# The first three weight tiles of a decoder layer on 8 cores: contraction in two halves, and one weight split moved ahead of the middle norm

**Profiler page.** One profiled execution on the slowest core, in us unless ns is written; L12 is line 12 of the kernel. 1 busy time (PEld: TensorE's weight loads), 2 busy tenths in 40 slices (PEclk: granted clock), 3 DMA queues, 4 the chain that ended last, 5 costly groups with the idle time before them and its releaser, 6 DMA issues.

```text
span 633.4 us, 13692 instructions; the slowest of 8 cores (627.0 to 633.4 us)
## 1 busy us (share of the span) xinstructions
PE 605.3 (96%) x5601; PEld 576.4 (91%) x5601; DVE 466.4 (74%) x798; ACT 370.9 (59%) x623; POOL 115.4 (18%) x181
## 2 busy tenths in 40 slices
PE   2999999999999999999999889999999999999994
PEld 2989999898998989999997668999999999999994
DVE  4887896969698695978587754877778777865432
ACT  4777555566755547484588664765655565554430
POOL 0070010101001010101013100233333333211122
PEclk9999999999999999999999999999999999999997
DMA  8923202121220212018894754746655565557601
GB/s 238 293 63 117 85 16 84 66 85 67 71 80 1 85 68 86 0 65 227 270 303 155 198 150 135 238 143 189 196 173 189 175 187 180 179 179 241 176 30 67
DMA packets 34535, 87.88 MB, mean 139 GB/s; under 512 B 8356, under 2 KB 12836, under 8 KB 33448
## 3 DMA queue, kind: packets, MB, share of 16 engines
q1 hardware_dynamic: 34328, 86.99, 44.5%
q10 hardware_dynamic: 144, 0.01, 0.0%
HBM read 77.45 MB, written 9.54 MB: 137 GB/s over the span
## 4 chain that ended last, share of the span: by engine, by line
PE 90%; DMA 3%; ACT 2%; issue 2%; DVE 1%; POOL 1%; POOLq 0%; SPq 0%; DVEq 0%; ACTq 0%
PE ps L1447 28%; PE ps L1449 27%; PE ps L1448 27%; DMA w_raw<-in_w 3%; PE ps L1654 2%; PE ps L1539 2%; PE ps L1628 2%; PE ps L1562 1%; DVE wv_lo L919 1%; PE ps L1662 1%; PE ps L1458 0%; ACT h_hi L658 0%; PE ps L1673 0%; ACT sq_first L665 0%; ACT xc L616 0%
## 5 line engine op out<-in xcount | busy, mean ns | idle before, releaser
L1447 PE MATMUL ps<-h_hi,w_hi 128*128 128x256 f32 (+1 forms) x512 | 145.6, 284 | 11.9 <-DVE w_lo L1075 11.9
L1447 PE MATMUL ps<-h_hi,s_hi 128*128 128x262 f32 (+1 forms) x512 | 146.6, 286 | 0.8 <-DVE ffr L1290 0.8
L1449 PE MATMUL ps<-h_hi,s_lo 128*128 128x262 f32 (+1 forms) x512 | 145.4, 284 | 0.0
L1448 PE MATMUL ps<-h_lo,s_hi 128*128 128x262 f32 (+1 forms) x512 | 145.3, 284 | 0.0
L1449 PE MATMUL ps<-h_hi,w_lo 128*128 128x256 f32 (+1 forms) x512 | 145.0, 283 | 0.0
L1448 PE MATMUL ps<-h_lo,w_hi 128*128 128x256 f32 (+1 forms) x512 | 144.6, 282 | 0.0
L923 DVE TENSOR_TENSOR s_lo<-w_raw,s_hi 128x1024 fp32r<-128x1024 f32 x88 | 108.0, 1231 | 22.5 <-ACT s_hi L559 22.4
L559 ACT ACTIVATE s_hi<-w_raw 128x1024 fp32r<-128x1024 f32 x88 | 92.1, 1050 | 31.8 <-PE ps L1449 24.0
L1447 PEld LDWEIGHTS ps<-h_hi,w_hi 128*128 128x128 f32 x512 | 97.6, 191 | 11.9 <-DVE w_lo L1075 11.9
L1447 PEld LDWEIGHTS ps<-h_hi,s_hi 128*128 128x128 f32 x512 | 96.8, 189 | 1.9 <-DVE ffr L1290 1.0
L1448 PEld LDWEIGHTS ps<-h_lo,w_hi 128*128 128x128 f32 x512 | 98.0, 191 | 0.0
(11 more groups left out here) (235 smaller groups left out, 1172.1 us busy)
## 6 DMA issues: line engine op xcount, KB each, us to landing
w_raw<-in_w SPq DMA_DIRECT2D x96, 512.0 KB, 4.1
xh<-in_x_past SPq DMA_DIRECT2D x6, 1024.0 KB, 5.3
keys_of_window<-rot SPq DMA_DIRECT2D x7, 512.0 KB, 3.1
values_of_window<-vst SPq DMA_DIRECT2D x14, 256.0 KB, 2.9
kf<-keys_of_window SPq DMA_DIRECT2D x5, 512.0 KB, 9.3
w_raw<-in_w SPq DMA_DIRECT2D x8, 256.0 KB, 4.7
rope<-in_rope_past SPq DMA_DIRECT2D x7, 256.0 KB, 3.6
ks<-in_cache_k SPq DMA_DIRECT2D x4, 448.0 KB, 7.6
```

Source lines behind the costliest of these rows:

```text
L1447: e.matmul(out, st_hi, mv_hi, start=first, stop=False)
L1448: e.matmul(out, st_hi, mv_lo, start=False, stop=False)
L1449: return e.matmul(out, st_lo, mv_hi, start=False, stop=last)
```

**Starting point.**

| | before |
|---|---|
| time, median of 3 runs (lowest to highest) | 635.71 us (634.37 to 636.45) |
| time of the profiled execution | 635.15 us |
| its span, slowest core (fastest core) | 633.4 us (627.0 us) |
| granted TensorE clock, die 0, die 1 | 0.995, 0.995 |
| TensorE busy (share of the span) | 605.3 us (96%) |
| TensorE weight load busy | 576.4 us (91%) |
| VectorE busy | 466.4 us (74%) |
| ScalarE busy | 370.9 us (59%) |
| GpSimd busy | 115.4 us (18%) |
| 16 DMA engines, mean rate | 139 GB/s |

**Task.**

```python
h = rmsnorm(x, p['g_mix'])
z = h @ p['w_in']                                    # D_MODEL = 1024, split into x_a, g_a, q, k, v
xa, ga, q, k, v = jnp.split(z, ...)
xa_c = causal_dwconv(concat(conv_a_hist, xa), ...)   # width 4
hs = rg_lru(xa_c, lru_h0, ...)                       # gated linear recurrence over the rows
ya = hs * gelu(ga)
yb = attend(partial_rope(q), partial_rope(k), v)     # 8 heads, three dilated windows, reach 2048
x = x + concat[ya, yb] @ p['w_out']
h = rmsnorm(x, p['g_ffn'])                           # the middle norm
uf = h @ p['w_ffn_gate']                             # D_FF = 3072
x = x + (gelu(causal_dwconv(uf_ext, ...)) * (h @ p['w_ffn_up'])) @ p['w_ffn_down']
y = rmsnorm(x, g_final)
```

**Modification.** The vectors of the norm gains are now the first transfer of the queue on SyncE (they were on the queue of ScalarE). Behind them come the first half of the contraction of x (slices 0 to 3), the first halves of weight tiles 0, 1 and 2, then the second half of x and the second halves of the three tiles; the tiles 3 to 6 follow whole. ScalarE and VectorE split in this order, with the squares of each half of x behind the half's splits on ScalarE. TensorE runs the first halves of tiles 0, 1 and 2 into three banks of PSUM, and then their second halves. The product with ones for the first norm stands ahead of tile 4 (it was ahead of tile 3). Waits on `w0_lo` count from tile 3 on. In the feed-forward part the split of the tile of `ahead(AT_GU + 1)` stands ahead of the root and the reciprocal of the middle norm on both engines; it was behind them.

```diff
--- before.py
+++ after.py
@@ -84,7 +84,7 @@
 N_DOWN = KD * G_DOWN
 AT_OUT, AT_GU, AT_DOWN = N_OWN, N_OWN + N_OUT, N_OWN + N_OUT + N_GU
 STREAM = AT_DOWN + N_DOWN
-RAW, RAW0, SPLIT = 4, 7, 5
+RAW, RAW0, SPLIT, EARLY, MS0_T = 4, 7, 5, 3, 4
 START = 1
 EARLY_SPLITS = (2, 4, 6)
 SWAP = [i + 8 if i < 8 else i - 8 if i < 16 else i for i in range(32)]
@@ -237,7 +237,8 @@
         ga_loaded, late_loaded = sem("gate_weights_loaded"), sem("late_par_loaded")
         w0_loaded = [sem(f"w0_loaded{i}") for i in range(RAW0)]
         w0_hi, w0_lo, xa_scaled, tabled = sem("w0_hi"), sem("w0_lo"), sem("xa_scaled"), sem("tabled")
-        w00_loaded, w00_hi, w00_lo = sem("w00_loaded"), sem("w00_hi"), sem("w00_lo")
+        w00_hi, w00_lo = sem("w00_hi"), sem("w00_lo")
+        w00_loaded = [sem(f"w00_loaded{i}") for i in range(2 * EARLY)]
         zeroed, gw_zeroed, gw_hi_done, gw_lo_done, sp_step = (sem(x) for x in ("zeroed", "gw_zeroed", "gw_hi_done", "gw_lo_done", "sp_step"))
         squared, summed, ms_done, root_done, rstd_done, normed, hi_done, lo_done = (
             sem(x) for x in ("squared", "summed", "ms_done", "root_done", "rstd_done", "normed", "hi_done", "lo_done"))
@@ -357,10 +358,10 @@
                 e.dma_start(rope[c % 2][:, :, 0:cols(c)], a["rope_own"] if c == LAST else a["rope_past"][c]).then_inc(rope_loaded[c % 2], 16)
 
             def load_w0(t):
-                if t == RAW0:
-                    e.wait_ge(w00_lo, 2)
-                elif t > RAW0:
-                    e.wait_ge(w0_lo, t - RAW0)
+                if RAW0 <= t < RAW0 + EARLY:
+                    e.wait_ge(w00_lo, EARLY + t - RAW0 + 1)
+                elif t >= RAW0:
+                    e.wait_ge(w0_lo, t - RAW0 - EARLY + 1)
                 e.dma_start(w_raw0[t % RAW0][:], a["w0"][t]).then_inc(w0_loaded[t % RAW0], 16)
 
             def load_s(n):
@@ -373,10 +374,12 @@
                     e.wait_ge(s_lo_done, n - RAW + 1)
                 e.dma_start(w_raw[n % RAW][HD * i:HD * i + HD], a["w"][n, HD * i:HD * i + HD]).then_inc(s_loaded[n % RAW], 16)
 
-            e.dma_start(xh[:, khalf(0)], a["x_past"][0, :, khalf(0)]).then_inc(x0_loaded[0], 16)
-            e.dma_start(w_raw0[0][:], a["w0"][0]).then_inc(w00_loaded, 16)
-            e.dma_start(xh[:, khalf(1)], a["x_past"][0, :, khalf(1)]).then_inc(x0_loaded[1], 16)
-            for t in range(1, RAW0):
+            e.dma_start(gains[:], a["gains"]).then_inc(gains_loaded, 16)
+            for h in range(2):
+                e.dma_start(xh[:, khalf(h)], a["x_past"][0, :, khalf(h)]).then_inc(x0_loaded[h], 16)
+                for t in range(EARLY):
+                    e.dma_start(w_raw0[t][:, khalf(h)], a["w0"][t, :, khalf(h)]).then_inc(w00_loaded[EARLY * h + t], 16)
+            for t in range(EARLY, RAW0):
                 load_w0(t)
             e.dma_start(lru_v[:], a["lru_v"]).then_inc(lru_loaded, 16)
             e.wait_ge(gw_zeroed, 1)
@@ -530,7 +533,7 @@
             def split_h(c):
 
                 if c == 1:
-                    e.wait_ge(w0_lo, 3 * JT - 1)
+                    e.wait_ge(w0_lo, 3 * JT - EARLY)
                 elif c < LAST:
                     e.wait_ge(summed, 3 * c)
                 for k in range(KD):
@@ -541,7 +544,7 @@
                         e.activation(h_hi[c % 2][:, k, 0:C], xh[:, k], ACT.Copy, scale=gains[:, 0, k:k + 1]).then_inc(hi_done, 1)
 
             def split_w0(t):
-                e.wait_ge(w0_loaded[t % RAW0], 16 * (t // RAW0) + (16 if t % RAW0 else 0))
+                e.wait_ge(w0_loaded[t % RAW0], 16 * (t // RAW0) + (16 if t % RAW0 >= EARLY else 0))
                 dst = (*w_hi, wv_hi)[t // JT][:, :, t % JT * P:t % JT * P + P]
                 e.activation(dst, w_raw0[t % RAW0][:], ACT.Copy).then_inc(w0_hi, 1)
 
@@ -647,23 +650,20 @@
                     e.activation(dst, src, ACT.Copy).then_inc(v_out, 1)
 
 
-            e.dma_start(gains[:], a["gains"]).then_inc(gains_loaded, 16)
             e.wait_ge(eps_set, 1)
             e.activation(rstd[0][:, 0:1], eps[:, 0:1], ACT.Sqrt)
 
             e.wait_ge(gains_loaded, 16)
-            for i in range(4):
-                e.wait_ge(x0_loaded[i // 2], 16)
-                for k in (2 * i, 2 * i + 1):
+            for h in range(2):
+                e.wait_ge(x0_loaded[h], 16)
+                for k in range(KD // 2 * h, KD // 2 * h + KD // 2):
                     e.activation(h_hi[0][:, k, 0:C], xh[:, k], ACT.Copy, scale=gains[:, 0, k:k + 1]).then_inc(hi0_done, 1)
-                if i < 2:
-                    e.wait_ge(w00_loaded, 16)
-                    e.activation(w_hi[0][:, khalf(i), 0:P], w_raw0[0][:, khalf(i)], ACT.Copy).then_inc(w00_hi, 1)
-            split_w0(1)
-            split_w0(2)
-            for i in range(4):
-                e.activation(sq_first[:, 2 * i:2 * i + 2], xh[:, 2 * i:2 * i + 2], ACT.Square).then_inc(sq0_done, 1)
-            for t in range(3, 3 * JT):
+                for t in range(EARLY):
+                    e.wait_ge(w00_loaded[EARLY * h + t], 16)
+                    e.activation(w_hi[0][:, khalf(h), t * P:t * P + P], w_raw0[t][:, khalf(h)], ACT.Copy).then_inc(w00_hi, 1)
+                for i in (2 * h, 2 * h + 1):
+                    e.activation(sq_first[:, 2 * i:2 * i + 2], xh[:, 2 * i:2 * i + 2], ACT.Square).then_inc(sq0_done, 1)
+            for t in range(EARLY, 3 * JT):
                 split_w0(t)
                 if t == 5:
                     root(0)
@@ -830,6 +830,7 @@
                     after_out(d - 1)
             ahead(AT_GU)
             after_out(KD - 1)
+            ahead(AT_GU + 1)
             e.wait_ge(ms2_done, 1)
             e.activation(rstd2[:], ps[:, 4, 0:W], ACT.Sqrt, bias=eps[:, 0:1]).then_inc(root2_done, 1)
             for f in range(FT + 1):
@@ -837,7 +838,8 @@
                     ahead(AT_GU + 2 * f)
                     gate_gelu(f - 1)
                 if f < FT:
-                    ahead(AT_GU + 2 * f + 1)
+                    if f:
+                        ahead(AT_GU + 2 * f + 1)
                     gate_tap(f)
                 if f:
                     split_ff(f - 1)
@@ -913,7 +915,7 @@
                 e.tensor_tensor(h_lo[LAST % 2][:], xT[:], h_hi[LAST % 2][:].bitcast(F32), ALU.subtract).then_inc(lo_done, 1)
 
             def split_w0(t):
-                e.wait_ge(w0_hi, t)
+                e.wait_ge(w0_hi, t - EARLY + 1)
                 at_ = slice(t % JT * P, t % JT * P + P)
                 hi, lo = ((w_hi[0], w_lo[0]), (w_hi[1], w_lo[1]), (wv_hi, wv_lo))[t // JT]
                 e.tensor_tensor(lo[:, :, at_], w_raw0[t % RAW0][:], hi[:, :, at_].bitcast(F32), ALU.subtract).then_inc(w0_lo, 1)
@@ -1065,16 +1067,15 @@
             e.memset(h_car[:], 0.0).then_inc(zeroed, 1)
 
             e.wait_ge(gains_loaded, 16)
-            for k in range(KD):
-                e.wait_ge(hi0_done, k + 1)
-                e.scalar_tensor_tensor(out=h_lo[0][:, k, 0:C], in0=xh[:, k], scalar=gains[:, 0, k:k + 1],
-                                       in1=h_hi[0][:, k, 0:C].bitcast(F32), op0=ALU.mult, op1=ALU.subtract).then_inc(lo0_done, 1)
-                if k in (1, 3):
-                    at_ = khalf(k // 2)
-                    e.wait_ge(w00_hi, k // 2 + 1)
-                    e.tensor_tensor(w_lo[0][:, at_, 0:P], w_raw0[0][:, at_], w_hi[0][:, at_, 0:P].bitcast(F32), ALU.subtract).then_inc(w00_lo, 1)
-            split_w0(1)
-            split_w0(2)
+            for h in range(2):
+                for k in range(KD // 2 * h, KD // 2 * h + KD // 2):
+                    e.wait_ge(hi0_done, k + 1)
+                    e.scalar_tensor_tensor(out=h_lo[0][:, k, 0:C], in0=xh[:, k], scalar=gains[:, 0, k:k + 1],
+                                           in1=h_hi[0][:, k, 0:C].bitcast(F32), op0=ALU.mult, op1=ALU.subtract).then_inc(lo0_done, 1)
+                for t in range(EARLY):
+                    at_ = slice(t * P, t * P + P)
+                    e.wait_ge(w00_hi, EARLY * h + t + 1)
+                    e.tensor_tensor(w_lo[0][:, khalf(h), at_], w_raw0[t][:, khalf(h)], w_hi[0][:, khalf(h), at_].bitcast(F32), ALU.subtract).then_inc(w00_lo, 1)
             for i in range(1, 4):
                 e.wait_ge(sq0_done, i + 1)
                 if i > 1:
@@ -1462,12 +1465,11 @@
 
                 hi, lo, n = h_hi[c % 2], h_lo[c % 2], cols(c)
                 wh, wl = w_hi[first // JT], w_lo[first // JT]
-                for j in range(JT):
+                for j in range(EARLY if c == 0 and first == 0 else 0, JT):
                     t = first + j
                     if c == 0:
-                        if t:
-                            e.wait_ge(w0_lo, t)
-                        if t == 3:
+                        e.wait_ge(w0_lo, t - EARLY + 1)
+                        if t == MS0_T:
                             mean_square(0)
                         if t == 7:
                             e.wait_ge(root_done, 1)
@@ -1482,9 +1484,6 @@
                         e.wait_ge(roped if j < 2 else raw_out, 2 * c)
```

(12 more changed lines are left out.)

**Effect.** New time over old: 1.0041, so close to no change.

The kernel with the change took 638.12 us (median; 637.08 to 640.65), the kernel before, on the same chip, 635.59 us (632.99 to 637.46): ratio 1.0041 with a 95% interval of 1.0030 to 1.0053. The change made the kernel slower by 0.41%, 2.6 us; the forecast was 635.2 us and no change, with 636.6 us as its upper end.

What follows compares the result with a forecast made beforehand. The prediction took TensorE, busy for 96% of the span, as the bound. Sum: 635.7 - 0.3 (opening) - 0.2 (middle norm) = 635.2 us, 8 in 10 between 633.5 and 636.6 us; faster 0.16, within 0.3% 0.79, slower 0.05.

Steps and rivals of the forecast that it cites:

- the bytes ahead of the twelfth tile are the same, so the end of the stage stays: Opening: the values wait for the twelfth tile behind a full queue, so only 0.3 us of the 0.9 us is kept.
- such pieces could cost up to 1 us: Opening transfers: half tiles mean smaller pieces, which could delay the whole queue by up to 1 us; slower had chance 0.05.
- the chain to the values: Opening: the twelfth tile's chain runs over a transfer from 18.93 to 30.4 us and ends with three rests at 37.9 us.
- TensorE starts 0.9 us earlier: Start of the kernel: with a smaller first transfer TensorE should start near 11.0 us, 0.9 us earlier.
- A head start becomes a wait at the values: Before the values: most of the 0.9 us turns into a longer wait, 1.7 us in place of 0.8 us.
- The middle norm: Split moved into ScalarE's 3.06 us gap: can return at most TensorE's 0.8 us wait, counted as 0.2 us.
- The gelu chain: Feed-forward behind the middle norm: this chain stays, so only 0.2 us of at most 0.8 us was counted.

**Why the prediction was wrong.**

**The cause of the slower time.** The change has two parts with opposite signs. The moved split at the middle norm, alone, made the kernel faster by 0.24% (ratio 0.9976, interval 0.9959 to 0.9993). The new order of the first three tiles costs more than that: with both parts the kernel was slower by 0.41%, so this part costs about 0.65%, some 4.1 us, if the two add up; no kernel had it alone. Its loss is seen in the opening, as a mean of the 8 cores: the ninth weight tile landed at 30.4 in place of 29.0 us and the twelfth at 35.0 in place of 33.7 us, the value products, which wait for the split of the twelfth, started at 38.3 in place of 36.8 us, and block 1, the second block of rows, at 53.5 in place of 51.3 us. Behind the opening nothing of these 2.2 us is won back: block 1 to attention takes 283.9 us in both.

**The step that failed: the bytes ahead of the twelfth tile are the same, so the end of the stage stays.** The bytes were the same (but for the small vectors of the gains) and they landed later: the third tile was complete at 15.6 in place of 14.0 us, the seventh at 22.5 in place of 21.2 us, the twelfth at 35.0 in place of 33.7 us. From 7 to 11 us the DMA engines were busy nearly all the time in both (a share of 0.84 to 1.10 in windows of 2 us, as the profile counts it), and moved less: 287 and 355 GB/s a core from 7 to 9 and from 9 to 11 us before, 251 and 254 GB/s after. In these 4 us a 2 KB piece of the half tiles took 129 ns on its engine in the mean, a 4 KB piece of the whole tiles 196 ns, so 4 KB in two pieces took 258 ns. With 1.5 MB of such tiles, 24 pieces of 4 KB for each of 16 engines, the estimate is 24 x 62 ns = 1.5 us, about what the third tile lost (1.6 us); with the half transfers alone in the old kernel it lost 0.9 us, where a 2 KB piece took 111 ns and the same estimate gives 24 x 26 ns = 0.6 us. There, though, the seventh and the twelfth tile came only 0.2 us later than in the old kernel, so the size of the pieces alone doesn't explain the 1.3 us at the end; what else does is open. That such pieces could cost up to 1 us stood in the prediction as an argument, and was left out of the sum. The Trainium skill, "DMA: Bandwidth & Descriptors", section "Rules for kernel authors", asks for at least 1 MiB in a transfer where the bandwidth counts. The direction agrees here: going from 512 KB to 256 KB for three tiles, in the old order, cost 0.26% (ratio 1.0026, interval 1.0011 to 1.0041).

A second limit moved with it. The prediction let the chain to the values run over a transfer that it took for the twelfth tile's; it is the ninth tile's, and behind it come splits in a row on ScalarE and VectorE. The change also puts the product with ones for the first norm behind one more tile, and ScalarE's root came at 25.5 in place of 22.1 us. So ScalarE, which had been idle for 2.0 us between the splits of the seventh and the twelfth tile, was idle for 0.4 us, and on four cores for none. With the product with ones put back the root was at 22.2 us and the values started at 37.8 us, still 1.0 us late, with ScalarE waiting for the transfers: the late transfers are the larger part, and the late root hides behind them.

**TensorE starts 0.9 us earlier: not so.** The first product came at 10.8 us in the mean, before at 10.4 us. The forecast was made from one core, the slowest; there the start did move from 11.9 to 9.9 us, while core 0 went from 9.0 to 11.2 us. From the landing of the first half of x to the first product it took 3.1 us, as the forecast had it, but before it had taken 3.4 us in the mean and 4.0 us on the slowest core, from which the gain was read. And that first half of x, which the old order had also as the first of its queue, landed at 7.7 in place of 7.0 us. The vectors of the gains, moved ahead because ScalarE was held by them, had landed only 0.2 us behind x on every core, so there were no more than 0.2 us to win. With the gains back on the other queue and all else as in the change, the first product was at 9.9 us and the kernel slower by 0.27% (interval 0.09% to 0.45%); the 0.14% between the two is within their intervals.

**A head start becomes a wait at the values: right, but its price was missed.** The pause ahead of the values grew from 0.7 to 1.7 us in the mean. It was counted as free, as time that TensorE would have spent waiting anyhow. On two of the 8 cores, which paused 2.4 and 2.5 us there, the granted clock then fell to 0.50 for part of the value products, and the stretch up to the gate products took 13.2 in place of 11.7 us. (The pauses are counted from product to product.) With the gains on ScalarE's queue, where TensorE was through with the eight tiles earlier and waited longer, four cores paused 2.4 to 2.8 us and all four paid 13.2 us; the others paused 1.3 to 1.6 us and took 11.7 to 11.9 us. So the head start was not free: in the mean of the cores this stretch took 12.6 in place of 11.7 us. A pause of 2.1 to 2.8 us didn't always bring the clock down: on one core of the changed kernel with 8 more waits 2.4 us passed without it.

**The middle norm: right in place and sign, too small.** The forecast let 0.2 us of the 0.8 us count. It measured 1.1 us, from 135.81 to 134.72 us between the middle norm and the last stage, on every core and in every kernel that has it. TensorE's wait of 0.8 us for the first feed-forward products went altogether, and 0.3 us came beside it. The gelu chain, which the forecast let keep most of it, did not.

**Attention, which the forecast took as untouched.** In the profile after it was 3.0 us longer than before. Over all kernels with the new order of products it took 52.5 to 55.2 us (mean 53.5), over those with the old order 52.0 to 52.6 us (mean 52.2). This is about 1.3 us, as large as the term of the middle norm. One of the changed kernels, with 52.5 us, lies within the old ones, and the cause stays open. Of the 3.0 us, 2.0 lie in pauses of TensorE that wait for nothing that the profile names (3.8 us in the mean before, 5.9 us after).

The sum, in means of the cores: 2.2 us (opening) + 1.3 us (attention) - 1.1 us (middle norm) = 2.4 us; 2.6 us were measured.

**What fell.** The 8 instructions that TensorE has fewer of shift the places at which it pauses for its next block of instructions in attention. With 8 fewer in the old kernel the ratio was 1.0000 (0.9987 to 1.0013), and with them put back into the changed one it stayed at 1.0041. The product with ones, which the change moves from 21.4 to 24.8 us, put back to 21.5 us gave a ratio of 1.0038: 0.5 us at the values and next to nothing in the time. It fell as the sole cause, not as the second limit named above.

**What stays open.** How the 0.65% divide between the pieces, the order and the gains ahead: the half transfers alone had 0.26%, but a part of this came by another road, a wait of about 1 us for the second half of x, behind which TensorE on two cores went on at the slow rate of its first products until 21.7 and 22.9 us, where that ends at 12.3 to 16.9 us in the old kernel. The old transfers under the new order of products were slower by 0.51%, the new transfers under the old order of products by 0.74%, each through waits of its own (1.7 to 4.7 us for the second half of x in the latter) and neither clear of the 0.41% or 0.65% it stands beside, so they don't answer it. And the longer attention.

**What to carry to other kernels.**

Behind a full DMA queue a finer cut of the first loads isn't free, though the bytes stay the same: ask when the last loads of the stage land, and change the first ones only if those don't move. Where a stage has an end that two engines share, look at how much slack each has there: here 1.6 of 2.0 us of ScalarE's slack went, and the sum had no term for it. Read a start-up stage on all cores before costing it; a gain of 2 us on the slowest core was here a loss in the mean. A split placed into a gap of its engine ahead of a wait that TensorE is known to have, as at the middle norm, is the part worth keeping alone.

**What the runs showed of the hardware.**

- A pause can cost more than its length. Where TensorE, busy until then, paused 2.4 to 2.8 us from product to product ahead of the values, on two cores of the changed kernel and on four with the gains on the other queue, the granted clock fell from 1.00 to 0.50 and the next stretch took 1.5 us more; behind a wait of 3.4 us it took 2.6 us more. With 8 more waits in the changed kernel one core fell behind a pause of 2.1 us, while another kept 1.00 behind 2.4 us.
- In attention TensorE pauses for 0.3 to 3.4 us at places that lie 126 products apart, waiting for nothing that the profile shows. With two instructions to a product and the waits between them these are blocks of 256 instructions, and the places move by 4 products when 8 instructions are dropped. Queue 8 carries packets of 16 KB (44 packets, 0.72 MB). The Trainium skill, "Runtime: NRT & Kernel Launch", section "Instruction fetch mechanics", says that instructions are refilled in blocks of 16 KiB, 256 instructions; this trace agrees in size and spacing. That the pauses are waits for this refill is inferred from both; no run here took the refill away.
- Mean time of a DMA piece in the full queue, 7 to 11 us: 196 ns for 4 KB and 129 ns for 2 KB, so half of the bytes took two thirds of the time. (The 4 KB are of the old kernel, the 2 KB of the changed one; with the half transfers alone the 2 KB took 111 ns.)
